# The loop over the two layers written out on four engines, and the work after the last weight tile left out in the last layer

## What was changed

`e.Fori(0, DEPTH)` becomes `range(DEPTH)` on SyncE, ScalarE, VectorE and TensorE, so the code of the layer stands twice and the numbers that the waits compare with become constants (`known`) instead of registers, except within the inner loops, which stay. GpSimd keeps its loop. Since the layer is now known in the program, the last one leaves out: the weighting of the last four tiles of x, all splits of x, the conversions and the loads past the stream's last tile; and its last store of x is issued ahead of the last square instead of behind it.

```diff
+        def known(e, v):
+            return v if isinstance(v, int) else e.snap(v)
...
             def layer(self, L):
                 for s in (LP, LV, LA, LG):
-                    self.b[s] = self.e.snap((L + 2) * s.n)
+                    self.b[s] = known(self.e, (L + 2) * s.n)
...
@@ SyncE @@
-            with e.Fori(0, DEPTH) as L:
+            for L in range(DEPTH):
...
-                with e.Fori(0, (N_LAYER - N_OUT) // RAW) as I:
-                    nb = e.snap(L * N_LAYER + N_OUT + I * RAW)
+                with e.Fori(0, (N_LAYER - N_OUT) // RAW - (L == DEPTH - 1)) as I:
+                    nb = known(e, L * N_LAYER + N_OUT + I * RAW)
                     for j in range(RAW):
                         load(nb, j)
             e.wait_ge(x_out, (DEPTH + 1) * 64)
             e.wait_ge(x_copied, 16)
             for j in range(RAW):
-                e.wait_ge(landed[j], 16 * (DEPTH * N_LAYER // RAW + 1))
+                e.wait_ge(landed[j], 16 * (DEPTH * N_LAYER // RAW))
...
@@ ScalarE @@
-            with e.Fori(0, DEPTH) as L:
+            for L in range(DEPTH):
...
+                final = L == DEPTH - 1
                 for j in range(4):
-                    if j < 3:
+                    if j < (1 if final else 3):
                         hi(nb, j + LEAD)
-                    else:
+                    elif not final:
                         for q in range(3):
                             e.wait_ge(h_free, passed_by + (q + 1))
                             e.wait_ge(x_w, next_w + (4 * q + 4))
                             e.activation(h_hi[:, 4 * q:4 * q + 4, :], proj[:, 32 + 4 * q:36 + 4 * q, :], ACT.Copy).then_inc(x_hi, 1)
                     e.wait_ge(x_new, made + (13 + j))
                     W.settle()
+                    if final and j == 3:
+                        e.dma_start(xs_out[L + 1][:, 12:16, :], proj[:, 12:16, :]).then_inc(x_out, 16)
                     e.activation(proj[:, 28 + j, :], proj[:, 12 + j, :], ACT.Square).then_inc(x_sq, 1)
+                if final:
+                    break
                 e.dma_start(xs_out[L + 1][:, 12:16, :], proj[:, 12:16, :]).then_inc(x_out, 16)
                 e.wait_ge(x_w, next_w + 16)
                 e.activation(h_hi[:, 12:16, :], proj[:, 44:48, :], ACT.Copy).then_inc(x_hi, 1)
                 hi(nb, 3 + LEAD)
...
@@ VectorE @@
-            with e.Fori(0, DEPTH) as L:
+            for L in range(DEPTH):
...
+                final = L == DEPTH - 1
                 for j in range(4):
-                    if j == 3:
+                    if j == 3 and not final:
                         e.wait_ge(x_w, next_w + 12)
                         rest_x(split, 0)
                         rest_x(split, 1)
                     e.wait_ge(pair_done, nb + (j + 3))
...
                     tt_(proj[:, 12 + j, :], proj[:, 12 + j, :], mm[:, j % 2, 256:512], ALU.add).then_inc(x_new, 1)
+                    if final:
+                        if j < 1:
+                            lo(nb, j + LEAD)
+                        continue
...
+                if final:
+                    break
                 e.wait_ge(x_w, next_w + 16)
                 rest_x(split, 2)
                 rest_x(split, 3)
                 lo(nb, 3 + LEAD)
...
@@ TensorE @@
-            with e.Fori(0, DEPTH) as L:
+            for L in range(DEPTH):
                 W.layer(L)
-                xs = e.snap(L * 17 + 18)
+                xs = known(e, L * 17 + 18)
```

More of the change, by code:

```diff
@@ L343, in layer @@
                 for s in (LP, LV, LA, LG):
-                    self.b[s] = self.e.snap((L + 2) * s.n)
+                    self.b[s] = known(self.e, (L + 2) * s.n)
             def tile(self, L, I, c):
                 for s in (MP, MV, MA, MG):
-                    self.b[s] = self.e.snap((L * 8 + I * 2 + (c + 2)) * s.n)
+                    self.b[s] = known(self.e, (L * 8 + I * 2 + (c + 2)) * s.n)
             def s5(self, L, I, more):
                 for s in (SP, SV, SA, SGp):
-                    self.b[s] = self.e.snap((L * 8 + I + (more + 2)) * s.n)
+                    self.b[s] = known(self.e, (L * 8 + I + (more + 2)) * s.n)
             def last_tile(self, L):
                 for s in (MP, MV, MA, MG, SP, SV, SA, SGp):
-                    self.b[s] = self.e.snap((L * 8 + 9) * s.n)
+                    self.b[s] = known(self.e, (L * 8 + 9) * s.n)
             def wait(self, s, name, back=0):
@@ L405, in _ @@
                 W.layer(L)
-                nb = e.snap(L * N_LAYER)
-                n_lam, n_u, n_in = e.snap((L + 1) * 128), e.snap((L + 1) * 16), e.snap(L * 34 + 2)
+                nb = known(e, L * N_LAYER)
+                n_lam, n_u, n_in = known(e, (L + 1) * 128), known(e, (L + 1) * 16), known(e, L * 34 + 2)
                 for j in range(N_IN):
@@ L430, in _ @@
                 with e.Fori(0, 4) as I:
-                    nb = e.snap(L * N_LAYER + N_IN + I * 8)
+                    nb = known(e, L * N_LAYER + N_IN + I * 8)
                     W.s5(L, I, 0)
@@ L440, in gate_loads @@
                 def gate_loads(I, more):
-                    nb = e.snap(L * N_LAYER + N_GATE + I * 12)
-                    g0 = e.snap(I * 3)
-                    gb = e.snap((L * N_GROUP + I * 3) * 2)
+                    nb = known(e, L * N_LAYER + N_GATE + I * 12)
+                    g0 = known(e, I * 3)
+                    gb = known(e, (L * N_GROUP + I * 3) * 2)
                     W.s5(L, I, 4)
@@ L458, in _ @@
                     gate_loads(I, True)
-                gate_loads(e.snap(L * 0 + 3), False)
+                gate_loads(known(e, L * 0 + 3), False)
                 with e.Fori(0, (N_GLU - N_SG) // RAW) as I:
-                    nb = e.snap(L * N_LAYER + N_SG + I * RAW)
+                    nb = known(e, L * N_LAYER + N_SG + I * RAW)
                     for j in range(RAW):
@@ L465, in _ @@
                 for tok in range(2):
-                    e.wait_ge(spilled[tok], e.snap((L + 1) * N_GROUP * 16 + 16))
+                    e.wait_ge(spilled[tok], known(e, (L + 1) * N_GROUP * 16 + 16))
                 W.settle()
@@ L471, in _ @@
                     e.dma_start(gin[:, g], gscr[g]).then_inc(gate_in[g], 16)
-                nb = e.snap(L * N_LAYER + N_GLU)
+                nb = known(e, L * N_LAYER + N_GLU)
                 for j in range(RAW):
                     load(nb, j)
-                nb = e.snap(L * N_LAYER + N_BR)
+                nb = known(e, L * N_LAYER + N_BR)
                 for n in range(N_GROUP):
@@ L721, in start @@
                 if I is None:
-                    return e.snap(L * N_LAYER + off), e.snap((L * (N_LAYER // RAW) + (off // RAW + 1)) * 16)
-                return e.snap(L * N_LAYER + I * g + off), e.snap((L * (N_LAYER // RAW) + I * (g // RAW) + (off // RAW + 1)) * 16)
+                    return known(e, L * N_LAYER + off), known(e, (L * (N_LAYER // RAW) + (off // RAW + 1)) * 16)
+                return known(e, L * N_LAYER + I * g + off), known(e, (L * (N_LAYER // RAW) + I * (g // RAW) + (off // RAW + 1)) * 16)
             e.sem_inc(joined, 1)
@@ L769, in _ @@
                         inv_sqrt(LA, "rs", rstd[:], sv[:, 1, :], sv[:, 0, :], lambda: W.wait(LV, "rs_v"))
[L770 removed]
+                        e.wait_ge(par_in, known(e, (L + 1) * 16))
                         LA.mark(e.activation(sp[:, 0, :], PR("log_dt", 0, ST), ACT.Exp), "s5_dt")
@@ L823, in gelu_tanh @@
                     SA.mark(e.activation(t5[:], t5[:], ACT.Tanh, scale=GELU), "g5t")
-                e.wait_ge(x_out, e.snap((L + 1) * 64))
+                e.wait_ge(x_out, known(e, (L + 1) * 64))
                 W.settle()
@@ L829, in _ @@
                     nb = start(L, N_IN, I, 8)
-                    nj = e.snap(L * N_JOIN + I * 8 + 1)
+                    nj = known(e, L * N_JOIN + I * 8 + 1)
                     W.s5(L, I, 0)
@@ L843, in _ @@
                     nb = start(L, N_GATE, I, 12)
-                    gb = e.snap(L * N_GROUP + I * 3)
-                    sb0 = e.snap((L * N_GROUP + I * 3 + 1) * 16)
+                    gb = known(e, L * N_GROUP + I * 3)
+                    sb0 = known(e, (L * N_GROUP + I * 3 + 1) * 16)
                     W.s5(L, I, 4)
@@ L946, in glu_hi @@
                     LA.mark(e.activation(ys[:, SG + 2 * j:SG + 2 * j + 2, :], proj[:, 2 * j:2 * j + 2, :], ACT.Copy), f"glu_hi{j}")
-                nj = e.snap(L * N_JOIN + 33)
+                nj = known(e, L * N_JOIN + 33)
                 for n in range(12):
@@ L1003, in _ @@
                         hi(nb, j + LEAD)
-                        e.wait_ge(x_new, e.snap(L * 16 + I * 4 + (j + 1)))
+                        e.wait_ge(x_new, known(e, L * 16 + I * 4 + (j + 1)))
                         W.settle()
@@ L1121, in s5_angles @@
                 def s5_angles():
-                    e.wait_ge(par_in, e.snap((L + 1) * 16))
+                    e.wait_ge(par_in, known(e, (L + 1) * 16))
                     W.wait(LA, "s5_dt")
@@ L1350, in _ @@
```

(71 more changed lines are left out.)

6 lines of the change are left out of this document (3 added, 3 removed).

## The computation

```python
D_MODEL, SEQ, DEPTH = 2048, 256, 2
for i in range(DEPTH):
    h = rmsnorm(x, norm_w[i])
    proj = h @ w_in[i]                      # S5 u and gate | SSD z, xBC, dt | q, k, v and gate | 3 merge gates
    (u, s5_gate, z, xbc, dt_raw, q, k, v, att_gate, merge_logits) = jnp.split(proj, pts, axis=-1)
    y_s5 = s5_mixer(u, ...) * silu(s5_gate)
    y_ssd = ssd_mixer(z, xbc, dt_raw, ...)
    y_att = window_attention(q, k, v, att_gate, ...)
    branches = einsum('blnw,nwd->blnd', stack(y_s5, y_ssd, y_att), w_branch[i])
    gates = sigmoid(merge_logits).reshape(bsz, L, 3, D_MODEL)
    x = x + sum(gates * branches, axis=2) @ w_out[i]
return x
```

## Where the time went without the edit

| | |
|---|---|
| time, median of 3 runs | 1841.12 us (1840.73 to 1841.15) |
| profiled execution, its own time | 1841.99 us |
| profiled execution, span | 1840.2 us |
| TensorE (PE) busy | 1807.7 us, 98% of the span |
| VectorE (DVE) busy | 1370.0 us, 74% |
| ScalarE (ACT) busy | 953.8 us, 52% |
| GpSimd (POOL) busy | 548.6 us, 30% |
| share of PE in the chain of work that ended last | 92% |
| instructions | 35029 |
| bytes moved by DMA | 377.00 MB, 205 GB/s |

### Profiler output for the unedited kernel

The page is one execution under the profiler, slowest core; times in us unless marked ns, Lnnn a source line. Parts: engine busy times, 40 slices in busy tenths (PEclk is TensorE's granted clock), DMA queues, the critical chain, the costliest instruction groups (busy, mean ns, idle before and its releaser), DMA issues.

```text
span 1840.2 us, 35029 instructions
## 1 busy us (share of the span) xinstructions
PE 1807.7 (98%) x11720; PEld 1552.0 (84%) x11720; DVE 1370.0 (74%) x1869; ACT 953.8 (52%) x1128; POOL 548.6 (30%) x632
## 2 busy tenths in 40 slices
PE   5999999999999999999999999999999999999998
PEld 5998888887887898888899888887887888988887
DVE  6987666788787777666679766678787876776667
ACT  5344444666666564334354344446666575643434
POOL 5053444162452010002412544433452700100044
PEclk9999999999999999999999999999999999999999
DMA  7465555566465547665655655556565555566655
GB/s 292 163 207 198 180 198 187 193 217 209 162 215 199 181 173 276 229 238 209 217 192 179 202 189 192 190 208 206 172 213 202 197 188 175 205 263 241 225 206 206
DMA packets 80788, 377.00 MB, mean 205 GB/s; under 512 B 20848, under 2 KB 27536, under 8 KB 41872
## 3 DMA queue, kind: packets, MB, share of 16 engines
q1 hardware_dynamic: 76560, 360.00, 56.3%
q0 software_dynamic: 2368, 10.99, 1.5%
q10 hardware_dynamic: 1760, 4.75, 0.6%
HBM read 356.00 MB, written 21.79 MB: 205 GB/s over the span
## 4 chain that ended last, share of the span: by engine, by line
PE 92%; DVE 3%; DMA 1%; issue 1%; ACT 1%; POOL 1%; ACTq 0%; SPq 0%; DVEq 0%; POOLq 0%
PE mm L1734 21%; PE mm L1781 15%; PE mm L1783 14%; PE mm L1782 14%; PE mm L1738 11%; PE mm L1724 2%; PE mm L1725 2%; PE mm L1726 2%; PE bs L1902 1%; PE b L1892 1%; PE bs L1908 1%; PE b L1959 1%; POOL ssum L512 1%; DMA raw<-in_stream 1%; DVE w_lo L1037 1%
## 5 line engine op out<-in xcount | busy, mean ns | idle before, releaser
L1037 DVE TENSOR_TENSOR w_lo<-raw,w_hi 128x2048 fp32r<-128x2048 f32 x299 | 696.0, 2333 | 164.2 <-ACT w_hi L718 163.1
L718 ACT ACTIVATE w_hi<-raw 128x2048 fp32r<-128x2048 f32 x299 | 570.2, 1913 | 402.7 <-DMA raw<-in_stream 400.0
L1734 PE MATMUL mm<-h_both,w_hi 128*128 128x512 f32 x1728 | 414.8, 392 | 0.0
L1734 PEld LDWEIGHTS mm<-h_both,w_hi 128*128 128x128 f32 x1728 | 317.4, 188 | 63.5 <-issue 0.3
L1781 PE MATMUL mm<-w_lo,h_both 128*128 128x512 f32 x768 | 305.7, 398 | 0.0
L1783 PE MATMUL mm<-w_hi,h_both 128*128 128x512 f32 x768 | 299.4, 390 | 0.0
L1782 PE MATMUL mm<-w_hi,h_both 128*128 128x512 f32 x768 | 299.3, 390 | 0.0
L1738 PEld LDWEIGHTS mm<-h_both,w_lo 128*128 128x128 f32 x1728 | 221.6, 191 | 8.4
L1738 PE MATMUL mm<-h_both,w_lo 128*128 128x256 f32 x1728 | 224.1, 283 | 0.0
L699 POOL TENSOR_TENSOR ssum<-ssum,proj 128x256 f32<-128x256 f32 x32 | 76.9, 2403 | 375.9 <-ACT proj L1006 349.4
L1781 PEld LDWEIGHTS mm<-w_lo,h_both 128*128 128x128 f32 x768 | 144.2, 188 | 31.7 <-issue 1.4
(11 more groups left out here) (341 smaller groups left out, 2649.0 us busy)
## 6 DMA issues: line engine op xcount, KB each, us to landing
raw<-in_stream SPq DMA_DIRECT2D x300, 1024.0 KB, 4.9
gscr<-gt SPq DMA_DIRECT2D x48, 256.0 KB, 6.1
gin<-gscr SPq DMA_DIRECT2D x24, 512.0 KB, 5.7
bd<-in_bdense SPq DMA_DIRECT2D x16, 384.0 KB, 5.2
lam<-lscr SPq DMA_DIRECT2D x128, 32.0 KB, 3.3
crow<-cscr POOLq DMA_DIRECT2D x16, 256.0 KB, 5.4
x_old<-out POOLq DMA_DIRECT2D x2, 2048.0 KB, 10.0
out<-proj ACTq DMA_DIRECT2D x8, 512.0 KB, 5.3
```

The lines of the kernel that those rows point to most:

```text
L718: e.activation(w_hi[:, j % RAW, :], raw[:, j % RAW, :], ACT.Copy).then_inc(hi_done, 1)
L1037: e.tensor_tensor(w_lo[:, j % RAW, :], raw[:, j % RAW, :], w_hi[:, j % RAW, :].bitcast(F32), ALU.subtract).then_inc(lo_done, 1)
L1734: e.matmul(mm[:, j % 2, :], w_hi[:, j % RAW, k * P:k * P + P], h_both[:, k].rearrange("p a t -> p (a t)"), start=k == 0, stop=False)
```

## A guess before measuring

The prediction took TensorE, busy for 98% of the span, to bound the kernel. It summed 2.3 us after the last matmul and 0.3 us between the layers to 2.6 us, forecasting 1838.5 us, range 1836.8 to 1840.4.

## On the chip

The kernel needs nearly the same time, 0.32% less.

The changed kernel takes 1834.91 us (1834.34 to 1837.49), the kernel before 1841.12 us (1840.32 to 1842.81) beside it: 6.2 us faster, a ratio of 0.9968 with a 95% interval of 0.9959 to 0.9977. The prediction was 1838.5 us, with a range from 1836.8 to 1840.4.

A forecast was written before the change was run, and what follows sets the result against it.

The forecast's parts named there:

- Inside a layer nothing: Inside each layer: no gain expected, as both layers took 838.8 us over the compared stretch in the trace before.
- writing the code twice costs nothing: Written-out second layer: no slowdown expected, since the first layer already runs code no loop has brought before and isn't slower.
- Between the layers 0.3 us: Between the layers: TensorE stands 1.56 us, partly for jump back and register work; estimated gain only 0.3 us.
- The store issued 1.07 us earlier against the last matmul: After the last matmul: without the splits of x the last store is issued near 1833.2 instead of 1834.27.
- the 0.2 us for the store ahead of the square: After the last matmul: the store, no longer behind the square, is issued another 0.2 us earlier.
- The landing at 4.4 us: Last store: without a competing load it gets the shortest landing, 4.4 us, and lands at 1837.6.
- From the landing to the end 0.3 us: End of the kernel: 0.3 us to close after the store's landing, so the span ends near 1837.9.
- the sum had 2.3: After the last matmul: the span ends near 1837.9 instead of 1840.2, 2.3 us less.
- The rival, 1844 us by fetches of the doubled code: Four engines fetch twice the code; TensorE waits some 2 us at several places, giving 1844 us; slower had chance 0.05.

## Looking back

### Why the prediction was wrong

The main cause: the kernel before works out in registers, on four engines, the numbers that its waits compare with, in both layers, and this costs time inside the layers, where the prediction had put nothing. With the code of both layers written out and constants, but the old end, the kernel took 1838.14 us against 1841.73 for the kernel before on the same chip; with the same code written out but the layer's number kept in a register it took 1840.65. So 2.5 of those 3.6 us come with the register work (35017 instructions against 33755), and not with the jump or the doubling of the code. By places it is less: up to 1.1 us of the 2.5 are lost in the last output projection and behind it, beyond what the kernel before loses there, and what the two kernels with registers both lose in the same places adds up to about 1.7 us. The 1.1 us that are left came when the jump went (1841.73 to 1840.65 us; the interval of that ratio, 0.9984 to 1.0003, leaves room for no difference). The profiles agree in size: 0.3 us around the boundary, and 0.8 for a stall of TensorE in the second layer that is gone although the registers are there; whether the jump made that stall is not shown. The second cause is of about the same size. The last of the four loads past the stream is under way beside the last store of x: with only these loads put back into the changed kernel it took 1837.63 us, with only the splits of x put back, on the same chip, 1835.43, and the changed kernel itself 1834.91 on another one. So the loads are worth 2.2 to 2.7 us, and the store landed in 2.7 us without them and in 6.3 with them.

Point by point:

- "Inside a layer nothing", since both layers took the same 838.8 us in the trace before. This failed: the stretch from the first matmul to the last one became 2.8 us shorter (1817.2 to 1814.4), 1.1 in the first layer up to its load of the old x. That two layers take the same time rules out a cost which only one has, such as a fetch of new code. It says nothing about a cost that both have, and I used it as if it did: both layers of the kernel before have the same stall of 0.8 us inside the compared stretch, near 118 and 1024 us, and the changed kernel has neither. Nor did the comparison reach the first 70 us of a layer, as it began at 87.91 and 993.27 us. The evidence was in the diff: the `snap`s that became constants leave 1274 instructions fewer with the old end (35029 to 33755).
- That writing the code twice costs nothing was right: with the registers kept and the code doubled the kernel took 1840.65 us, against 1841.73. The Trainium skill, "Runtime: NRT & Kernel Launch", section "Instruction fetch mechanics", has the crossing of a block of instructions in straight code mostly hidden, and a stall at a taken branch whose target is outside the window of two pages; both agree with the traces. Behind the jump back TensorE stood for 1.56 us, though the split of x that it needed was done about 0.4 us before its last matmul of the first layer ended, and ScalarE stood for 2.23 us with nothing in the profile to wait for. Both are gone in straight code with the same registers. That the fetch makes these two stalls is not shown by a run.
- Between the layers 0.3 us, since later splits of x gate the same tile. The reason was right and the size half of it: of TensorE's 1.56 us, 0.85 came back as a wait for a later part of x, and the part around the boundary went from 257.5 to 257.2 us without the jump. With constants too it is 256.9, so the gain from jump and register work, which the prediction had put together at 0.3, was 0.6.
- The store issued 1.07 us earlier against the last matmul. It came 1.02 earlier (2.17 to 1.15 us behind it). The reason was partly wrong: with the splits left in and the conversions out, the store was issued after 1.14 us too, as VectorE then had time for the first splits before the last matmul ended. What held the additions back before was VectorE's whole load, conversions with splits. And of the 0.2 us for the store ahead of the square, nothing came from the order: with constants and the store still behind the square it was issued 0.13 us after the last addition, in the changed kernel 0.12, in the kernel before 0.28.
- The landing at 4.4 us. This term was mis-sized: it was 2.7 us. 4.4 was the shortest landing in the trace before, but that store, like all others there, ran beside loads of the stream, so no row showed one alone. With only the loads put back the landing was 6.3 us. The Trainium skill, "DMA: Bandwidth & Descriptors", section "Issuing engines are not separate DMA queues", says that transfers started by different engines run on the same 16 DMA engines and interleave; the trace agrees, with a store of ScalarE at 2.7 us alone and 6.3 beside a 1 MB load of SyncE.
- From the landing to the end 0.3 us: it was 0.9. So the tail shrank by 3.4 us (8.1 to 4.7), where the sum had 2.3: 1.0 by the earlier store and 2.3 by what lies behind the issue (5.9 to 3.6 us), which the prediction put at 5.9 to 4.7.
- The rival, 1844 us by fetches of the doubled code, has nothing for it in any run.

Open: 0.8 us of the profiled 7.0 lie before the first matmul (14.89 to 14.09). All six other profiles with written-out layers start at 13.9 to 14.2 too, with registers or without, but the profiled run of the kernel before was also 0.9 us above its median, so I can't say whether the change made it. Nor is it settled by which path the registers of SyncE, ScalarE and TensorE delay the first layer: with them TensorE stalls 1.1 us near 118 us, behind a raw tile that is used 6.5 us after its issue instead of 4.8. Nor why, with the jump gone, the same tile of the second layer is on time while the registers are still there.

### What to carry to other kernels

Before a loop over few turns is judged by its jump, count the register instructions that its index puts ahead of waits: here about 1260 of them on engines that feed a full TensorE cost 1.7 to 2.5 us of 1841, and the jump about 1.1 by the medians, 0.3 of it where it stood. Equal times of two turns rule out only what differs between them. That nobody reads a transfer doesn't make it free: look at what lands beside the last store, and price the store by one that runs alone, or admit that no row shows one.

### What the runs showed of the hardware

- A 512 KB store took 2.7 us from issue to landing with nothing beside it, 4.4 us beside the last part of a 1 MB load (issued 2.0 us earlier), and 6.3 us beside one issued 1.0 us earlier. With the loads past the stream back but no conversions or splits, the tail was the same 7.8 us as with all of them: an earlier store ran beside more of the load and landed no sooner.
- The same 1 MB load came into use 6.5 us after its issue in the kernel with registers on three engines, and 4.8 us in the one with constants. In the former the DMA engines moved a last trickle of packets (about 47 GB/s in single slices of 0.175 us) until 93 us, after the bulk had ended near 91.6 us. The same load of the second layer, in the same kernel, was used after 4.8 us. I had not expected instructions that touch no data to go with that, and no run here explains it.
- A jump back at the end of a layer's code cost ScalarE 2.23 us and TensorE up to 1.56 us in place, and the kernel 0.3 us around that place (257.5 to 257.2 us) and about 1.1 in all (medians of 1841.73 and 1840.65 us, whose ratio can't be told from 1).
